# A 32x32-block convolution, banks returned lane by lane, reordered loads and an earlier weighing of scores in a hybrid mLSTM and pooling layer

### What is the reference?

```python
# B=16, S=2048, D=1024, 4 heads of 256 channels, chunks of 128 tokens
def hybrid_layer(x, ...):
    h = rms_norm(x, norm_pre_g)
    u_a, z_a, q, k, v, o, z_b, gates, g_a, g_b = split(h @ w_in)
    y_a = (pooled(u_a) @ pool_mix * pool_scale) * silu(z_a)   # windows 2, 4, 8, 16
    q, k = split(silu(centred_depthwise_conv(concat(q, k), conv_qk_w, conv_qk_b)))  # 5 taps per channel
    hb = mlstm(q, k, v, gates forward) + mlstm(q, k, v, gates backward)
    y_b = rms_norm_per_head(hb) * sigmoid(o) * silu(z_b)
    merged = sigmoid(g_a + b0) * (y_a @ w_proj_pool) + sigmoid(g_b + b1) * (y_b @ w_proj_mlstm)
    return x + rms_norm(merged @ w_out, norm_post_g)

def mlstm_direction(q, k, v, i_pre, f_pre):   # chunk by chunk, stabilised
    C = keep * C_before + add * (k_w.T @ v)   # 256x256 state, and a vector n likewise
    scores = (q @ k.T) * decay                # 128x128 within a chunk
    num = scores @ v + scale * (q @ C_before)
    h = num / max(|den|, exp(-m))
```

### What was edited?

The convolution now takes query and key channels in one item (32 items of 80 matmuls on 32x32 blocks instead of 64 of 20 on 64x64), with one PSUM bank for each of four channel groups; blocks of a group land turned by 0, 32, 64 or 96 partitions, and the host turns w_q, the taps and the biases to match. Queries and keys before the convolution have buffers of their own. ScalarE gives each of the four banks back by itself, over up to three steps. The order of items, the steps that hold them, and the bank rings are new: 14 of 20 items of the first head lie under the x tiles, and the first 8 items of a third or fourth head in pass2 two heads earlier. At the start x has eight buffers instead of four, the identity is loaded apart from the masks, and weight loads are issued at other places, the weights of the fold (wut, mixb) at x tile 8. In pass2, weigh stands right behind state. The size of the scratch for dynamic DMAs is given as 8192.

The diff, cut to its core:

```diff
-    p[:, P_CW:P_CW + 80] = cw.reshape(5, 16, 128).transpose(2, 1, 0).reshape(128, 80)
-    cb = np.asarray(inp["conv_qk_b"][0], np.float32).reshape(8, 2, 2, 64)
-    slots = np.stack([cb[:, 0, 0], cb[:, 1, 0], cb[:, 1, 1], cb[:, 0, 1]], 1)
-    p[:, P_CB:P_CB + 16] = slots.reshape(16, 128).T
+    cw = cw.reshape(5, 16, 128)
+    cw = np.concatenate([np.roll(cw[:, 0:8], 64, 2), cw[:, 8:16]], 1)
+    p[:, P_CW:P_CW + 80] = cw.transpose(2, 1, 0).reshape(128, 80)
+    cb = np.asarray(inp["conv_qk_b"][0], np.float32).reshape(8, 2, 128)
+    cb = np.stack([cb[:, 0], np.roll(cb[:, 1], 32, 1)], 1)
+    p[:, P_CB:P_CB + 16] = cb.reshape(16, 128).T
...
-    NI = 6 * NG
+    NI = 5 * NG
     LAG = 6
     C8 = 8 * NT
-    nc = bass.Bass("TRN2", target_bir_lowering=False)
+    nc = bass.Bass("TRN2", target_bir_lowering=False, dynamic_dma_scratch_size=8192)
...
+    def q4(g):
+        return [("Q", ci, g) for ci in (2, 3, 0, 1)]
+
+    def conv(g):
+        return [("C", 0, g)]
+
+    def needs(g):
+        return sorted({g, min(g + 1, NG - 1), max(g - 1, 0)})
+
+    order_x = q4(0) + q4(1) + conv(0) + q4(2) + conv(1) + q4(3) + conv(2) + conv(3)
+    order_o = [("Q", ci, g) for a in (0, 2) for c0 in (2, 0) for g in (a, a + 1) for ci in (c0, c0 + 1)] + [u for g in range(NG - 1, -1, -1) for u in conv(g)]
+    order_b = q4(3) + q4(2) + conv(3) + q4(1) + conv(2) + q4(0) + conv(1) + conv(0)
+    order_f = q4(3) + q4(2) + q4(1)[:2] + conv(3) + q4(1)[2:] + conv(2) + q4(0) + conv(1) + conv(0)
+    BACK_ALL = (0, 1, 2, 3, 3, 4, 4, 5, 6, 6, 7, 7, 8, 9, 9, 10, 10, 11, 12, 14)
+    BACK = (0, 1, 2, 3, 4, 6, 6, 7, 8, 9, 11, 14)
+    AHEAD = 2 * NG
+    U_AHEAD, U_BACK = 8, 14
+    U_FWD = (4, 5, 6, 7, 9, 10, 11, 12, 14, 15)
+    UNDER = {4: 1, 5: 1, 6: 1, 7: 1, 8: 1, 9: 1, 10: 1, 11: 1, 12: 2, 13: 1, 14: 1, 15: 2}
     K0 = sum(UNDER.values())
+    V0_AT = {t: [0, 1, 2] if t == 3 else [t - 1] for t in range(3, NT)}
+
+    def order_of(H):
+        return order_x if H == 0 else (order_o, order_b, order_f, order_f)[H % NH]
...
+    def back_items(P, i):
+        if P % NH == 0:
+            return [k for k in range(NI) if BACK_ALL[k] == i]
+        if P % NH < NH - 1:
+            return [AHEAD + j for j in range(NI - AHEAD) if BACK[j] == i]
+        return []
+
+    def ahead_items(P, t):
+        return [t // 2] if P % NH < NH - 2 and t % 2 == 1 else []
+
+    def u_step(P, s):
+        if P % NH == NH - 2:
+            return [(s - NT) // 2] if s >= NT and s % 2 == 1 else []
+        if P % NH == NH - 1:
+            if s < NT:
+                return [U_AHEAD + s] if s < U_BACK else []
+            return [U_AHEAD + U_BACK + U_FWD.index(s - NT)] if s - NT in U_FWD else []
+        return []
+
+    V_AT = {0: 3, 1: 3, 2: 4, 3: 4, 4: 5, 5: 5, 6: 5, 7: 6, 8: 6, 9: 7, 10: 7, 11: 7, 12: 8, 13: 8, 14: 9, 15: 9}
+    U_AT = {3: 1, 4: 1, 5: 1, 6: 2, 7: 1, 8: 1, 9: 1, 10: 2, 11: 2, 12: 2, 13: 2, 14: 1, 15: 2, 16: 1}
+    G_AT = 9
+    K_AT = {3: 0, 6: 1, 10: 2, 13: 3}
...
-        idenths = tile(es, "idenths", [64], BF16)
+        identq = tile(es, "identq", [32], BF16)
...
+        qpre = tile(es, "qpre", [2, S + 4], BF16)
...
-            qkpre = tile(st, "qkpre", [2, S + 4], BF16)
+            kpre = tile(st, "kpre", [2, S + 4], BF16)
...
-            diag = tile(st, "diag", [4, 5, 64], BF16)
+            diag = tile(st, "diag", [4, 5, 32], BF16)
...
-            xin = tile(st, "xin", [4, 1024])
+            xin0 = tile(st, "xin0", [4, 1024])
+        with contextlib.ExitStack() as st:
+            pad(st, "padb3", 16928)
+            xin4 = tile(st, "xin4", [4, 1024])
...
-        RINGS = {"under": (ps_u0, ps_u1), "first": (ps_u0, ps_u1, ps_b, ps_nc), "out": (ps_u0, ps_u1),
-                 "end": (ps_u0, ps_u1, ps_nb, ps_nc), "back": (ps_u0, ps_u1, ps_nb, ps_nc), "ahead": (ps_u0, ps_u1)}
+        RINGS = {"begin": (ps_u0, ps_u1, ps_na, ps_nb), "out": (ps_u0, ps_u1), "late": (ps_u0, ps_u1, ps_s, ps_p),
+                 "end": (ps_nb, ps_nc, ps_b, ps_na), "back": (ps_u0, ps_u1, ps_nb, ps_nc), "ahead": (ps_u0, ps_u1)}
...
+        def lane_places(H, k):
+            c = item_of(H, k)[0] == "C"
+            if H == 0 and k >= K0:
+                return [("first", 0, k)] * (4 if c else 1)
+            if H == 0:
+                t = under_slots[k]
+                late = ("x", 0, t + 1) if t + 1 < NT else ("first", 0, K0)
+                return [("x", 0, t)] * 2 + [late] * 2 if c else [("x", 0, t)]
+            if H % NH == 0:
+                t, sq = out_slots[k], H // NH - 1
+                late = ("o", sq, t if out_slots[min(k + 1, NI - 1)] == t else t + 1)
+                return [("o", sq, t)] * 2 + [late] * 2 if c else [("o", sq, t)]
+            if H % NH > 1 and k < AHEAD:
+                return [("f", H - 2, 2 * k + 1)]
+            i = BACK_ALL[k] if H % NH == 1 else BACK[k - AHEAD]
+            return [("b", H - 1, min(i + d, NT - 1)) for d in ((0, 0, 1, 2) if c else (0,))]
...
-                mine = [(at_[1] + j) % len(ring) for j in range(1 if item_of(H, k)[0] == "Q" else 2)]
+                mine = [ring[(at_[1] + j) % len(ring)] for j in range(N_LANES[item_of(H, k)[0]])]
                 at_ = (st_, at_[1] + len(mine))
-                mine = [ring[j] for j in mine]
-                names = [id(b) for b in mine]
                 item_banks.append(mine)
-                item_free.append(max(used.get(m, 0) for m in names))
-                for m in names:
-                    used[m] = H * NI + k + 1
-        first_end = next(k for k in range(NI) if stage_of(NH, k) == "end") if NSEQ > 1 else NI
+                item_free.append(max(used.get(id(b), 0) for b in mine))
+                for j, b in enumerate(mine):
+                    used[id(b)] = lane_out[(H, k, j)]
...
+        qk_pre = (qpre[:, 0], qpre[:, 1], kpre[:, 0], kpre[:, 1])
+        LANES = ((2, 0, 0), (3, 1, 1), (0, 2, 2), (1, 3, 3))
...
             def load_x(sq, t):
-                n = sq * NT + t
-                if n >= 4:
-                    e.wait_ge(v_xn, n - 3)
-                e.dma_start(out=xin[:, t % 4, :], in_=x_d[sq, t * 128:(t + 1) * 128, :]).then_inc(x_ld[t % 4], 16)
+                if t >= 8:
+                    e.wait_ge(v_xn, t - 7)
+                e.dma_start(out=xin_at(t), in_=x_d[sq, t * 128:(t + 1) * 128, :]).then_inc(x_ld[t % 8], 16)
...
-                    e.dma_start(out=cst[:, 0:512], in_=cst_d[:, 0:512]).then_inc(c_in[0], 16)
+                    e.dma_start(out=cst[:, 0:128], in_=cst_d[:, 0:128]).then_inc(c_in[0], 16)
                     e.dma_start(out=par[:, :], in_=par_d).then_inc(c_in[1], 16)
+                if t == 5:
+                    e.dma_start(out=cst[:, 128:512], in_=cst_d[:, 128:512]).then_inc(c_in[5], 16)
...
+                    e.wait_ge(a_un, max(unit_out(H, ("Q", c, gg)) for c in range(4) for gg in needs(g)))
                     for j in range(5):
                         col = slice(g * 512 + j, g * 512 + j + 512)
-                        for oh in range(2):
-                            for ih in range(2):
-                                rows, s = slice(ih * 64, ih * 64 + 64), (oh + ih) % 2
-                                ins = e.matmul(banks[ih][oh * 64:oh * 64 + 64, :], diag[rows, ci + s, j, :], qkpre[rows, s, col],
+                        for ci, bk, turn in LANES:
+                            for r in range(4):
+                                rows, o = slice(r * 32, r * 32 + 32), (r + turn) % 4 * 32
+                                ins = e.matmul(banks[bk][o:o + 32, :], diag[rows, ci, j, :], qk_pre[ci][rows, col],
                                                start=(j == 0), stop=(j == 4))
                 ins.then_inc(p_un, 1)
...
+                        for k in back_items(h, i):
+                            item(H + 1, k)
+                    for j in u_step(h, i):
+                        u_unit(sq, j)
...
+                    for k in ahead_items(h, t):
+                        item(H + 2, k)
+                    for j in u_step(h, NT + t):
+                        u_unit(sq, j)
...
             for t in range(NT):
                 x_tile(t)
-                if t >= 1:
-                    v0_tile(0, t - 1)
+                for tv in V0_AT.get(t, []):
+                    v0_tile(0, tv)
...
+            def items_at(place):
+                for H, k, lane in lane_lists.get(place, []):
+                    kind, ci, g = item_of(H, k)
+                    n = H * NI + k
+                    e.wait_ge(p_un, n + 1)
+                    if kind == "Q":
+                        e.copy(qk_pre[ci][:, 2 + g * 512:2 + (g + 1) * 512], item_banks[n][0]).then_inc(a_un, 1)
+                    else:
+                        cl, bk, _ = LANES[lane]
+                        cg = (0 if cl < 2 else 8) + (H % NH) * 2 + cl % 2
+                        act(qkt[H % 2][:, cl, g * 512:(g + 1) * 512], item_banks[n][bk], AF.Silu, bias=par[:, P_CB + cg:P_CB + cg + 1]).then_inc(a_un, 1)
...
```

(120 more changed lines are left out.)

136 lines of the change are left out of this document (45 added, 91 removed).

### Where does the old version spend its time?

How to read it: one execution, slowest core, us unless ns; L and a number is a source line. 1 busy time by engine, 2 the same in 40 slices (tenths; PEclk the granted TensorE clock), 3 DMA queues, 4 the chain that set the end, 5 groups by cost and what they waited for, 6 DMA issues and landing times.

```text
span 1724.3 us, 33884 instructions; the slowest of 8 cores (1713.6 to 1725.3 us)
## 1 busy us (share of the span) xinstructions
PE 1630.8 (95%) x10166; PEld 862.5 (50%) x10354; DVE 801.4 (46%) x2078; ACT 748.3 (43%) x1649; POOL 370.6 (21%) x589
## 2 busy tenths in 40 slices
PE   4889999999999999999988899999999999999998
PEld 3445555555555444444443455555565554444443
DVE  4336748475464322222434584664736542111246
ACT  4665555645443233333344555555554421111123
POOL 3202203031131123332111030221302211222221
PEclk9999999999999999999999999999999999999998
DMA  7932322224021534343963322241230160212247
GB/s 193 187 78 49 70 39 44 38 57 81 14 38 25 110 80 88 97 91 81 259 200 99 65 41 45 43 70 21 61 58 13 34 99 4 49 28 46 41 159 240
DMA packets 121006, 135.25 MB, mean 78 GB/s; under 512 B 91136, under 2 KB 99456, under 8 KB 116608
## 3 DMA queue, kind: packets, MB, share of 16 engines
q0 software_dynamic: 9504, 53.22, 17.7%
q1 hardware_dynamic: 111328, 79.86, 17.3%
HBM read 142.22 MB, written 23.07 MB: 96 GB/s over the span
## 4 chain that ended last, share of the span: by engine, by line
PE 91%; issue 3%; DMA 2%; ACT 2%; DVE 1%; DVEq 0%; POOL 0%; SPq 0%; ACTq 0%; POOLq 0%
PE ps_b L495 26%; PE ps_u L495 26%; PE ps_n L495 19%; PE ps_p L495 8%; PE ps_s L495 7%; PE ps_u L562 4%; DMA xT<-x_ch 1%; ACT qkt L847 1%; DMA xin<-x 1%; DMA cst<-consts 1%; PE ps_n L762 1%; PE ps_n L512 0%; ACT qkpre L882 0%; ACT L847 0%; DVE sp L1221 0%
## 5 line engine op out<-in xcount | busy, mean ns | idle before, releaser
L495 PE MATMUL ps_b<-wog,xT 128*128 128x512 bf16 x972 | 233.0, 379 | 3.2
L1196 DVE SCALAR_TENSOR_TENSOR cst<-cst,gx,ps_p 128x512 f32<-128x512 f32 x168 | 125.3, 746 | 169.8 <-PE ps_p L495 169.2
L1442 POOL TENSOR_SCALAR cbf<-cst,gx 128x512 bf16<-128x512 f32 x120 | 98.2, 818 | 279.9 <-DVE cst L1196 276.7
L1490 POOL TENSOR_TENSOR mgT<-tA,tB 128x512 bf16<-128x512 f32 x64 | 80.9, 1264 | 342.0 <-DVE tB L1323 342.0
L495 PEld LDWEIGHTS ps_b<-wog,xT 128*128 128x128 bf16 x1024 | 99.2, 98 | 95.8 <-issue 1.7
L495 PE MATMUL ps_u<-xT,wqk 128*128 128x512 bf16 x505 | 124.7, 387 | 13.5 <-ACT qkt L847 11.0
L847 ACT ACTIVATE tmp<-ps_n,rr 128x256 f32<-128x256 f32 x128 | 60.6, 473 | 146.4 <-DVE rr L1278 146.4
L495 PE MATMUL ps_n<-xT,wqk 128*128 128x512 bf16 x459 | 109.8, 379 | 1.5
L495 PE MATMUL ps_b<-wv,xT 128*128 128x256 bf16 x768 | 99.5, 273 | 0.0
L847 ACT ACTIVATE tgs<-ps_b 128x256 f32<-128x256 f32 x256 | 84.2, 381 | 29.2 <-PE ps_b L495 26.2
L847 ACT ACTIVATE qkt<-ps_u,par 128x512 bf16<-128x512 f32 x118 | 74.7, 684 | 39.0 <-PE ps_u L562 37.5
(11 more groups left out here) (264 smaller groups left out, 2995.4 us busy)
## 6 DMA issues: line engine op xcount, KB each, us to landing
xin<-x SPq DMA_DIRECT2D x32, 512.0 KB, 4.6
w<-w POOLq DMA_DIRECT2D x16, 1024.0 KB, 10.6
ybT<-x SPq DMA_DIRECT2D x32, 512.0 KB, 6.6
wog<-w_og POOLq DMA_DIRECT2D x8, 1024.0 KB, 10.4
y<-yo SPq DMA_DIRECT2D x16, 512.0 KB, 4.2
y<-ybT SPq DMA_DIRECT2D x15, 512.0 KB, 4.0
wv<-w_v POOLq DMA_DIRECT2D x8, 544.0 KB, 6.1
wqk<-w_k POOLq DMA_DIRECT2D x8, 512.0 KB, 7.0
```

What stands on the lines that cost most here:

```text
L495: ins = e.matmul(out, l, r, start=(i == 0), stop=(i == n - 1))
L1196: e.scalar_tensor_tensor(cst32[:, n % 2, :, :], cst32[:, (n - 1) % 2, :, :], gxs(GK, 0 if fwd else 1, H % NH, i), src, ALU.mult, ALU.add). ...
L1442: e.tensor_scalar(cbf[:, (t + 1) % 2, :, 0:256], cst32[:, m % 2, :, :], gxs(GS, 0, h, t + 1), 1.0, ALU.mult, ALU.mult).then_inc(g_cf, 1)
L1490: e.tensor_tensor(mgT[:, oc, g * 512:(g + 1) * 512], tA[:, k, :], tB[:, k, :], ALU.add).then_inc(g_mg, 1)
```

### How fast was the old version?

| what | value |
|---|---|
| median of 3 runs | 1723.79 us (1722.25 to 1724.28) |
| profiled execution, its own time | 1726.96 us |
| its span on the slowest core (core 4) | 1725.3 us; other cores 1713.6 to 1724.3 us |
| busy, share of the span | PE 95%, PEld 50%, DVE 46%, ACT 43%, POOL 21% |
| chain that ended last | PE 91%, issue 3%, DMA 2%, ACT 2%, DVE 1% |
| mean granted TensorE clock, by core | 0.986 to 0.994 |
| DMA | 135.25 MB, mean 78 GB/s |

### What was expected?

The prediction took the kernel to be bound by TensorE almost everywhere (busy 95%, 91% of the chain). Savings of 26 + 10 + 3 - 4 = 35 us gave 1689 us, range 1664 to 1713.

### Faster or slower?

Run time went up by 1.6%.

The changed kernel takes 1751.07 us (median of 4, 1750.04 to 2043.9) against 1723.94 us before (median of 4, 1722.25 to 1724.28): the ratio is 1.0159, 95% interval 1.0145 to 1.0174, so it is 27 us slower. Cores that ran at a lower granted clock, as those of one die did in the execution of 2043.9 us, are left out of every comparison, and the cores beside them are used where they kept the full one.

What follows compares the result with a forecast made beforehand.

Steps and rivals of the forecast that it cites:

- The convolution: Convolution items, 64 before and 32 after: 1.6 us for an item, 51 us in all instead of 77, saving 26 us.
- The way to the other side: Convolution items: block matmuls 60 ns apart, 4.84 us an item, 155 us in all, kernel about 1793 us; chance of slower 0.10.
- The start: First 110 us, TensorE idle 33.5 us: more x buffers, smaller first load, more items under x tiles save 10 us.
- The earlier weighing: TensorE's waits for the weighed scores, 8.7 us in sum: weighing earlier takes back perhaps 3 us.
- The four-bank items: Items whose four banks return over several steps: new waits like the 11.7 us for silu results, 4 us lost.

### Why was the prediction wrong?

The measured time is 1751 us, 27 us slower; 1689 us were forecast, 35 us faster. The terms of the sum one by one.

**The convolution: right, and a little under-rated.** Forecast were 26 us from an item of 1.6 us. An undelayed item takes 1.285 us where two of before took 2 x 1.21 us, since all sixteen blocks of a tap run at once and a tap starts 0.22 us behind the last. Put back on 64x64 blocks with nothing else changed, the kernel took 28 us more (1778.4 against 1750 us). The prediction read 242 ns for a tap out of an item of 1.21 us; in both kernels a tap starts about 0.22 us behind the last, and the rest is paid once for an item, so half as many items save a little more. By the Trainium skill ("TensorE: Matmul & The Clock Gate", Part 3, packing small matmuls) a 4 by 4 packing of 32x32 tiles runs concurrently with about 4 ns for each further tile; the trace agrees, as sixteen matmuls of a first tap start within 54 ns. The way to the other side that the prediction feared, 60 ns for each block matmul and so 4.84 us for an item, did not happen.

**The start: right by itself, and partly taken back.** 10 us were forecast from the earlier loads and from more items under the x tiles. The first backward pass starts at 93.8 to 98.3 us on the eight cores, against 101.5 to 107.4 us before, 8.6 us earlier on the mean. The parts are larger than the sum shows. With everything else as changed, but items of two banks on 64x64 blocks, it starts at 91.9 to 96.0 us on four cores at the full clock, 10 us earlier than the same cores before. Items of four banks on the same 64x64 blocks take 8 us of this back (101.0 to 103.1 us on these cores), and the 32x32 blocks return 6.

**The earlier weighing: the wrong sign.** 3 us were forecast as gained, out of 8.7 us of waits for the weighed scores. Those waits went (0.3 us left), and with the weighing put back alone the kernel is 10 us faster (ratio to before 1.0103 against 1.0159), its forward passes 472.1 instead of 481.5 us. The prediction saw that this DVE work would now stand ahead of the denominators (two operations, 0.60 us together), and let it lessen the gain, but did not ask who waits for the denominators. The denominators lead to rr, rr to ScalarE's tmp, and TensorE waits for tmp before its next backward numerators: 12.9 us in 21 places, none before. Where the forward passes that hold eight items were left with four it shows more: such a pass takes 58.4 us with the early weighing and 54.4 us with the old.

**The four-bank items: 4 us forecast as lost, about 41 measured, and this is the step that decided.** With the same matmuls on 64x64 blocks, the kernel took 1735 us with items of two banks and 1776 us with items of four (the slowest of the four cores of a die, granted clock 0.99 to 1.00; 1722 us for the kernel before). The loss lies mostly in the backward passes. All eight are together 392.5 us long against 349.1, while their columns fell from 322.6 to 303.4 us, and TensorE is idle in them for 51.0 instead of 6.7 us. The prediction took one row of waits, 11.7 us for silu results, as the measure of what could come. None of those waits lay in a backward pass of the kernel before; in the changed kernel's backward passes the waits for silu results are 21 us. It did not ask what the new order does to ScalarE in that stage. Three things came together there:

- All 16 silus of a head are now in the backward pass, 8 of them were in the forward pass. In one pass ScalarE is busy 29.0 instead of 26.4 us, and TensorE's columns fell from 41.8 to 35.4 us: there is less to hide behind. With 11 us of ScalarE's other work in each pass given to GpSimd the kernel is 10 us faster.
- An item needs all four banks of its ring, so it waits until the ring is empty, and what follows waits for it. With a fifth bank in one pass that pass fell from 57.0 to 52.5 us. With items of two banks (64x64 blocks, granted clock 1.00) the first head's pass took 54.4 us instead of 64.3, with 2.8 instead of 12.9 us of idle time. In the whole kernel, waits for silu results rose from 17.2 to 36.9 us.
- The items lie unevenly: in the second and third heads' passes five steps of sixteen have none, and TensorE waits 0.6 to 1.2 us five times in each pass for ScalarE's eviction of the values (16.0 us in all, none before in these passes). The same five empty steps alone, in the six backward passes with convolution items of the kernel before, made that kernel 30 us slower, 17 us of it in such waits.

The three are not independent, so their prices don't add up. When the steps were evened in the changed kernel, the waits for values went from 18.8 to 2.8 us and came back as waits for banks, and the kernel was 11 us slower; with the old weighing in both kernels the two were the same within the noise (ratios 1.0093 and 1.0103). So with items of four banks, full steps alone don't help. When ScalarE took all four banks in the step of the item, the kernel was 14 us slower. In the first heads' passes the granted clock was also lower, 0.95 and 0.91 where it was 1.00 before; this is at most 0.05 x 62.1 + 0.09 x 57.0 = 8 us. Once in the trace it fell to half at the end of such a wait.

By the Trainium skill ("TensorEngine Tiling (Array Packing)", Performance Considerations, PSUM Bottleneck) tiling speeds up TensorE but not the eviction of PSUM, which may then bound. The trace agrees: an item of 80 matmuls takes 1.28 us, and the four silus behind it about 0.69 us each, 2.8 us.

In sum, from kernel to kernel, each by the slowest of the four cores of a die at a mean granted clock of 0.98 to 1.00: 1722 us before, 1735 with the other parts of the change, 1776 with items of four banks as well, 1748 with the 32x32 blocks. So the blocks gained 28 us, the four-bank items and the steps that go with them lost 41, and the rest lost 13. In this rest the weighing accounts for 10 us of loss, if it costs there what it cost in the changed kernel, and the start for a gain of about 10. The remaining 13 us or so, with the order of the items and the items ahead in the forward passes, stay open, and so does how the 41 us divide between a held ring and the places of the items. The step from two banks to four was measured with 64x64 blocks; that it costs the same with 32x32 blocks is assumed.

### What carries over to other kernels?

Where an engine is 95% busy, a change that takes work off it can lose its gain in the stage where the work was the cover for another engine's latency: count for each step what the other engine must deliver in it, and compare with what is left to do. Don't let one item take the whole ring of banks. Where items fill the waits of another engine, look at what an empty step leaves bare: in the kernel before, five of them cost 30 us, but filling them did not help while each item held four banks. Before an operation is moved ahead of another to end one wait, look up who waits for the one that now comes later.

### What did the runs show of the hardware?

- Four blocks of one channel group, on four row groups of the array, write one PSUM bank at different partitions, and rounds of sixteen 32x32 matmuls of 512 columns start 215 to 216 ns apart, as plain 128x128 matmuls of 512 columns do (eight take 1.89 us and the last of them 0.38 us, so (1.89 - 0.38) / 7 = 0.216 us).
- Rounds of four 64x64 matmuls of 512 columns are as far apart, 0.21 to 0.24 us (ten rounds: 1.97 us from the first start to the tenth, 219 ns a round). So a round costs about the same with either size of block, and the smaller blocks save because an item needs five rounds instead of ten.
- At the end of a wait of 2.23 us the granted clock of TensorE fell to half, and eight matmuls took 3.29 us instead of 1.89 us.
